# Stick-breaking attention layer on one core: q's second token half of each pair projected inside the pair itself, k's second half last

## The chip, the core and the metric

One Trainium2 chip, one of its cores. The time is device microseconds of one execution; the median of 3 runs of the kernel before is 1277.12 us (1275.8 to 1277.52). TensorE is called PE in the profile's rows, VectorE DVE, ScalarE ACT, GpSimd POOL, SyncE SP.

## The reference: what is computed

One encoder layer (DEPTH = 1, 1024 tokens, model width 1024, 16 heads of 64, float32): RMSNorm, stick-breaking attention, residual, RMSNorm, SwiGLU feed-forward, residual. The part that the change touches:

```python
q, k, v = jnp.split(h @ w_qkv, 3, axis=-1)
for blk in range(seq // Q_BLOCK):                     # blocks of 128 query tokens
    z = einsum('bhqd,bhkd->bhqk', q[t0:t1], k[:t1]) * scale
    log_stay = where(before, log_sigmoid(-z), 0.0)
    log_pass = cumsum(log_stay, axis=3, reverse=True) - log_stay
    a = where(before, exp(log_sigmoid(z) + log_pass), 0.0)
    outs.append(einsum('bhqk,bhkd->bhqd', a, v[:t1]))
```

## The kernel before, in words

Every float32 product is made from a high and a low part of each operand, in three matmuls: high x high, high x low, low x high. ScalarE writes the high part (a copy with rounding), VectorE or GpSimd the low part (a subtraction), each from the same bank or raw weight.

**First stage** (up to about 47 us). The 8 token tiles are normed, transposed and split into hnT_hi and hnT_lo. Between the tiles' transposes TensorE already projects q and k of pair 0, by `project_first`. A call is one half of a token half: 24 matmuls of 256 columns. `FIRST_ACC` lists the four token halves (k 0, q 1, k 1, q 0), each with a bank; `FIRST_PARTS` says after which tile's transposes which block comes; `FIRST_TILES` which tiles' low halves a block waits for. The last two blocks (k 1 and q 0) come behind tile 7.

**Attention stage** (to about 518 us). The 16 heads are worked in 8 pairs; pair p has 20 slots, one for each chunk of scores. A slot s of TensorE's `step` holds, in this order: the product of A and v for the chunk of 9 slots before (L1711, L1713), the first projection part of the slot (L1637 to L1639), the transposes of A for the chunk of 7 slots before (L1737; in slots 6 and 9 also those of v, L1724), the scores z (L1756, L1757), and the other parts of the slot. The order on each engine is written out by hand; nothing is planned at run time, and the middle six pairs are a loop of two steps.

Scores of slots 0 to 9 use q's first token half (rows "X"), those of slots 10 to 19 the second ("Y"). The scores of slot 0 need the first half of k, those of slot 1 the second. ScalarE makes two sigmoids from each chunk of scores (A, L859, and stay, L861); VectorE scans stay (L1303) and multiplies it into A (L1307) row by row, up to two slots later; the tile `stay` has one copy, so a chunk's sigmoids wait for the rows of the group before. AT_hi (ScalarE) and AT_lo (VectorE, L1200) are the two parts of A's transposes. Both bank pairs, of scores and of transposes, are used in turn, so TensorE's transposes wait for the low half of two before, and its product with v for that of two slots before.

**Projections within a pair.** A part is one k-tile (of 8) of a token half (of 2) of v, k or q: three 512-column matmuls into one of two banks `ACCB`. `PARTS_UPTO` says how many parts are done before each slot. In pair p they are: v of p, then k of p + 1, then q of p + 1, 16 parts each, halves 0 and 1 in turn; 12 parts in each 5 slots. When a half is complete, ScalarE copies its high parts (`qk_hi`, two copies for k, four for q; v goes through `vT` and a transpose), and VectorE subtracts the low parts (`qk_lo`, L1258), which frees the bank (`acc_free`). `VT_SLOT`, `K_SLOT` and `Q_SLOT` say in which slot that stands in ScalarE's and VectorE's order; q's second half is taken in slot 0 of the next pair. `acc_full`, `acc_hi` and `acc_free` count the halves in the order in which they are made.

**Weights.** Each 128-column unit (512 KB) comes by SyncE's queue into one of two raw buffers, when the unit two before has been split. `SPLIT_SLOT` says in which slot ScalarE copies its high part (`split_hi`, L745) and GpSimd makes the low part (`split_lo`, L1088), into the buffer whose projections are done.

**The last pair** (p = 7, proj=False) projects only v: 16 parts, done by slot 6. Then a tail finishes the last products with v and multiplies by w_o (L1685 to L1687). The feed-forward behind it is not touched.

Each engine's `step(0, first=True)` is pair 0: no products with v before slot 9, no transposes of A before slot 7. There all 7 parts of slots 0 to 2 stand before the scores of slot 0.

## Time and profile before

| | |
|---|---|
| median of 3 runs | 1277.12 us (1275.8 to 1277.52) |
| the profiled execution | 1279.53 us |
| its span, first to last instruction | 1277.4 us |
| mean granted TensorE clock | 0.993 of full |
| busy, whole span | PE 1238.0 (97%), DVE 955.7 (75%), ACT 648.6 (51%), POOL 509.3 (40%) |
| chain that ended last | PE 89%, DVE 5%, POOL 2% |

The busy shares are means over stages with different limits. In the timelines a row is: start (us from the span's start), length, engine, line of the kernel, operation, what it writes and reads, shape, count, and in brackets the idle time of that engine just before, with what ended it. Lengths of neighbouring rows overlap a little, since an instruction's end is recorded after the next has begun; the distance between starts is what a step costs.

### The profile page before, as it was taken

What the parts mean: (1) busy time and instruction counts of PE and PEld (TensorE: products, weight loads), DVE (VectorE), ACT (ScalarE), POOL (GpSimd) and SP (SyncE); (2) the same over time, 40 slices, a digit from 0 to 9 for tenths busy, and PEclk for the clock granted to TensorE, in tenths of its full rate; (3) what the DMA queues carried; (4) which work ended last, traced back from release to release, by engine and by line L of the source; (5) the groups of instructions that cost most, each with busy time, mean ns of one, the idle gap of its engine ahead of it and who ended that gap; (6) DMA issues with size and microseconds to landing.
All of it is one profiled execution on the core that took longest, in us unless ns stands there. A gap on an engine that the chain in (4) does not pass through costs nothing.

```text
span 1277.4 us, 17934 instructions
## 1 busy us (share of the span) xinstructions
PE 1238.0 (97%) x6288; PEld 1045.7 (82%) x6288; DVE 955.7 (75%) x1088; ACT 648.6 (51%) x1205; POOL 509.3 (40%) x394
## 2 busy tenths in 40 slices
PE   6999999999999997799989999999999999999997
PEld 6888888888888886687878888888888888888886
DVE  7699899898999899746768666667666677585557
ACT  5677777777767677434443223223223334554443
POOL 2110111101011000046447677666667666574443
PEclk9999999999999999899999999999999999999999
DMA  5110101000000000432414534534544438986643
GB/s 214 34 34 18 34 18 34 32 18 33 17 33 18 32 17 1 149 100 99 135 59 177 190 138 151 187 127 164 182 153 150 176 124 300 337 282 194 197 132 132
DMA packets 58748, 147.51 MB, mean 115 GB/s; under 512 B 5168, under 2 KB 5168, under 8 KB 58672
## 3 DMA queue, kind: packets, MB, share of 16 engines
q1 hardware_dynamic: 58096, 144.46, 32.8%
q10 hardware_dynamic: 576, 2.10, 0.5%
q8 instruction: 40, 0.66, 0.2%
q14 instruction: 36, 0.29, 0.1%
HBM read 106.43 MB, written 40.11 MB: 115 GB/s over the span
## 4 chain that ended last, share of the span: by engine, by line
PE 89%; DVE 5%; POOL 2%; ACT 1%; DMA 1%; issue 1%; SPq 0%; DVEq 0%; POOLq 0%; ACTq 0%
PE bank L1818 11%; PE bank L1820 11%; PE bank L1822 11%; PE bank L1637 7%; PE bank L1638 6%; PE bank L1639 6%; PE bank L1898 5%; PE bank L1900 5%; PE bank L1899 5%; PE bank L1737 4%; PE bank L1711 3%; PE bank L1713 3%; PE bank L1757 3%; PE bank L1756 2%; PE bank L1685 1%; PE bank L1686 1%
## 5 line engine op out<-in xcount | busy, mean ns | idle before, releaser
L1088 POOL TENSOR_TENSOR w_lo<-raw,w_hi 128x1024 fp32r<-128x1024 f32 x21 | 51.8, 2468 | 368.7 <-ACT w_hi L745 368.7
L1303 DVE TENSOR_TENSOR_SCAN stay<-stay,diag_one 128x256 f32<-128x256 f32 (+7 forms) x128 | 180.0, 1407 | 3.7 <-ACT stay L861 3.7
L1487 DVE TENSOR_TENSOR wl<-wraw,wh 128x512 fp32r<-128x512 f32 x77 | 107.1, 1418 | 70.6 <-ACT wh L1017 70.6
L753 ACT ACTIVATE AT_hi<-bank 128x512 fp32r<-128x512 f32 (+1 forms) x160 | 89.0, 557 | 135.9 <-PE bank L1737 135.2
L1128 POOL TENSOR_TENSOR wl<-tl,wh 128x512 fp32r<-128x512 f32 x63 | 93.9, 1491 | 123.8 <-DVE t2f L1416 94.0
L1182 POOL TENSOR_TENSOR hl<-raw,hh 128x512 fp32r<-128x512 f32 x77 | 111.1, 1458 | 79.0 <-ACT hh L1015 79.0
L1818 PE MATMUL bank<-S_hi,wh 128*128 128x512 f32 x348 | 135.7, 390 | 1.6 <-POOL wl L1128 1.6
L1822 PE MATMUL bank<-S_hi,wl 128*128 128x512 f32 x348 | 135.4, 389 | 0.0
L1820 PE MATMUL bank<-S_lo,wh 128*128 128x512 f32 x348 | 135.4, 389 | 0.0
L1637 PE MATMUL bank<-hnT_hi,w_hi 128*128 128x512 f32 x336 | 134.2, 399 | 0.0
L1638 PE MATMUL bank<-hnT_lo,w_hi 128*128 128x512 f32 x336 | 132.2, 393 | 0.0
L1639 PE MATMUL bank<-hnT_hi,w_lo 128*128 128x512 f32 x336 | 131.9, 393 | 0.0
L1200 DVE TENSOR_TENSOR AT_lo<-bank,AT_hi 128x512 fp32r<-128x512 f32 (+1 forms) x160 | 100.4, 628 | 28.3 <-ACT AT_hi L753 27.0
L1898 PE MATMUL bank<-wh,hh 128*128 128x512 f32 x308 | 119.8, 389 | 0.0
L1899 PE MATMUL bank<-wl,hh 128*128 128x512 f32 x308 | 119.8, 389 | 0.0
L1900 PE MATMUL bank<-wh,hl 128*128 128x512 f32 x308 | 119.8, 389 | 0.0
L956 ACT ACTIVATE wh<-tl 128x512 fp32r<-128x512 f32 x63 | 39.5, 627 | 155.5 <-DVE tl L1416 155.5
L1307 DVE TENSOR_TENSOR A<-A,stay 128x256 f32<-128x256 f32 (+7 forms) x128 | 108.4, 857 | 0.1
L1818 PE MATMUL bank<-A_hi,wh 128*128 128x512 f32 x272 | 106.0, 390 | 0.0
L1822 PE MATMUL bank<-A_hi,wl 128*128 128x512 f32 x272 | 105.8, 389 | 0.0
L1820 PE MATMUL bank<-A_lo,wh 128*128 128x512 f32 x272 | 105.8, 389 | 0.0
L1120 POOL TENSOR_TENSOR wl<-raw,wh 128x512 fp32r<-128x512 f32 x67 | 100.0, 1508 | 7.0 <-ACT wh L960 7.0
(166 smaller groups left out, 3059.3 us busy)
## 6 DMA issues: line engine op xcount, KB each, us to landing
raw<-in_units SPq DMA_DIRECT2D x76, 512.0 KB, 4.0
raw<-hops SPq DMA_DIRECT2D x77, 256.0 KB, 3.5
wdr<-in_units SPq DMA_DIRECT2D x22, 512.0 KB, 6.2
wsums<-wdT SPq DMA_DIRECT2D x11, 1024.0 KB, 4.9
hops<-S SPq DMA_DIRECT2D x11, 1024.0 KB, 4.9
wraw<-wsums SPq DMA_DIRECT2D x44, 256.0 KB, 3.4
hops<-H SPq DMA_DIRECT2D x11, 768.0 KB, 3.3
wraw<-in_units SPq DMA_DIRECT2D x33, 256.0 KB, 3.9
```

What stands on the lines that cost most here:

```text
L1182: nc.gpsimd.tensor_tensor(slot[n % NG][1][:, :], hraw[:, n % RAWS, :], slot[n % NG][0][:, :].bitcast(F32), ALU.subtract).then_inc(hl_ready, 1)
L1303: nc.vector.tensor_tensor_scan(st, st, diag_one[:, 0:w], 0.0, ALU.mult, ALU.add).then_inc(scan_done, 1)
L1307: nc.vector.tensor_tensor(a, a, st, ALU.mult).then_inc(row_done, 1)
L1637: nc.tensor.matmul(out_ap, wh, hi, start=(kt == 0), stop=False)
L1638: nc.tensor.matmul(out_ap, wh, lo, start=False, stop=False)
L1639: mm = nc.tensor.matmul(out_ap, wl, hi, start=False, stop=(kt == KT - 1))
L1818: nc.tensor.matmul(dst[:, :], w_h, left_hi[:, kt, :], start=(start and kt == 0), stop=False, skip_group_check=True)
L1820: nc.tensor.matmul(dst[:, :], w_h, left_lo[:, kt, :], start=False, stop=False, skip_group_check=True)
L1822: mm = nc.tensor.matmul(dst[:, :], w_l, left_hi[:, kt, :], start=False, stop=(kt == 3), skip_group_check=True)
L1898: nc.tensor.matmul(dst, hh[:, rows_], w_h[:, :], start=start, stop=False, skip_group_check=True)
L1899: nc.tensor.matmul(dst, hh[:, rows_], w_l[:, :], start=False, stop=False, skip_group_check=True)
L1900: return nc.tensor.matmul(dst, hl[:, rows_], w_h[:, :], start=False, stop=stop, skip_group_check=True)
```

## The change

Pair 0 enters the attention stage with k and the first half of q only; q's second half of a pair is projected in that pair. The order of halves in pair p becomes q 1 of p, v 0, v 1, then k 0, q 0 and k 1 of p + 1; in pair 0 v 0, v 1, q 1, k 0, q 0, k 1. `ACC_SEQ` holds that order, and `PARTS_UPTO` has two tables: pair 0 has one part a slot in slots 1 and 2 (8 in slot 0), the other pairs 3, 3, 2, 3, 3, 2, 3, 3, 2, 2, 3, 2, 3, 2, 2, 3, 2, 3, 2, 0; in slot 9 all parts stand before the scores. q's weights therefore stay in their buffer to the next pair. q's second half is taken in slot 3 (in pair 0 in slot 9), k's halves in slots 13 and 19, q's first half in slot 16, and the splits stand in slots 3, 9 and 19. The scores of slot 1 wait for k's second half, those of slot 10 for q's. The last pair has 24 parts (q 1 and v).

```diff
@@ -133,20 +133,35 @@
     return t_slot_of_step + s - T_LAG
-ACC_OFF = {"v": 0, "k": 2, "q": 4}
+ACC_SEQ = {False: [("q", 1), ("v", 0), ("v", 1), ("k", 0), ("q", 0), ("k", 1)],
+           True: [("v", 0), ("v", 1), ("q", 1), ("k", 0), ("q", 0), ("k", 1)]}
 UNIT_OFF = {"v": 0, "k": 1, "q": 2}
-SPLIT_SLOT = {1: "v", 8: "k", 14: "q"}
-VT_SLOT = {5: 0, 8: 1}
-K_SLOT, Q_SLOT = {10: 0, 14: 1}, 17
+SPLIT_SLOT = {3: "v", 9: "k", 19: "q"}
+SPLIT_AFTER = {"v": 1, "k": 3, "q": 6}
+VT_SLOT = {False: {6: 0, 9: 1}, True: {2: 0, 8: 1}}
+K_SLOT, Q_SLOT, Q1_SLOT = {13: 0, 19: 1}, 16, {False: 3, True: 9}
 WO_SPLIT = {16: 0, 18: 1}
 WO_SPLIT_TAIL = {2: (2, 3), 4: (4, 5), 6: (6, 7)}
-PARTS_UPTO = [12 * (s // 5) + (0, 2, 4, 7, 9)[s % 5] for s in range(SLOTS + 1)]
+PARTS_UPTO = {False: [0, 3, 6, 8, 11, 14, 16, 19, 22, 24, 26, 29, 31, 34, 36, 38, 41, 43, 46, 48, 48],
+              True: [0, 8, 9, 10, 12, 14, 16, 18, 21, 24, 26, 29, 31, 34, 36, 38, 41, 43, 46, 48, 48]}
 def acc_base(p):
-    return 4 if isinstance(p, int) and p == 0 else 10 + 6 * (p - 1)
+    return 3 if isinstance(p, int) and p == 0 else 9 + 6 * (p - 1)
+def acc_at(first, kind, c):
+    return ACC_SEQ[first].index((kind, c))
+def hi_base(p):
+    return 3 if isinstance(p, int) and p == 0 else 7 + 4 * (p - 1)
 def unit_base(p):
@@ -154,9 +169,9 @@
     return 2 if isinstance(p, int) and p == 0 else 5 + 3 * (p - 1)
-def step_units(p, kind):
-    return acc_base(p) + ACC_OFF[kind], unit_base(p) + UNIT_OFF[kind]
+def unit_of(p, kind, c=0):
+    return unit_base(p) - 1 if (kind, c) == ("q", 1) else unit_base(p) + UNIT_OFF[kind]
 def unit_parity(par, first, kind):
@@ -166,17 +181,23 @@
 def fill_parts(s, first):
-    upto = PARTS_UPTO[s + 1]
-    if first and s < 3:
-        upto = PARTS_UPTO[3]
-    parts = [("vkq"[n // 16], n % 16 // 8, n % 8)
-             for n in range(PARTS_UPTO[3] if first and s in (1, 2) else PARTS_UPTO[s], upto)]
-    return (parts, []) if first and s == 0 else (parts[:1], parts[1:])
-ACC_END = acc_base(PAIRS - 1) + 2
+    upto = PARTS_UPTO[first]
+    parts = [ACC_SEQ[first][n // 8] + (n % 8,) for n in range(upto[s], upto[s + 1])]
+    return (parts, []) if first and s == 0 or s == 9 else (parts[:1], parts[1:])
+def qk_slot(s, first, proj, tail):
+    if tail:
+        return []
+    if s == Q1_SLOT[first]:
+        return [("q", 1)]
+    if not proj:
+        return []
+    return [("k", K_SLOT[s])] if s in K_SLOT else [("q", 0)] if s == Q_SLOT else []
+ACC_END = acc_base(PAIRS - 1) + 3
 WO_UNIT = unit_base(PAIRS - 1) + 1
 T_TRANS = T_START + T_PER_STEP * PAIRS
 T_END = T_TRANS + NT + 20
@@ -196,11 +217,11 @@
 Z_ALL = SLOTS * PAIRS
-FIRST_ACC = [("k", 0), ("q", 1), ("k", 1), ("q", 0)]
-FIRST_PARTS = {1: [(0, 0)], 3: [(3, 0)], 4: [(0, 1)], 5: [(1, 0)], 6: [(2, 0)], 7: [(1, 1)], NT: [(2, 1), (3, 1)]}
-FIRST_TILES = [(2, 4), (4, 6), (6, 8), (2, 8)]
+FIRST_ACC = [("k", 0), ("k", 1), ("q", 0)]
+FIRST_PARTS = {1: [(0, 0)], 3: [(2, 0)], 4: [(0, 1)], 6: [(1, 0)], NT: [(1, 1), (2, 1)]}
+FIRST_TILES = [(2, 4), (6, 8), (2, 8)]
@@ -767,9 +788,9 @@
                 nc.scalar.activation(junk_s[:, :], acc[:, t, :], ACT.Square,
                                      accum_out=ss[:, t:t + 1]).then_inc(sq_done, 1)
                 if t == 1:
-                    split_hi(0, 0, 0, 16)
+                    split_hi(0, 1, 0, 16)
                 if t == 3:
-                    split_hi(1, 1, 1, 16)
+                    split_hi(1, 0, 1, 16)
                 if t == 5:
                     split_hi(2, FIRST_V_SLOT, 0, 32)
                 if t:
@@ -794,9 +815,9 @@
             def split_next(p, par, first, kind):
-                index, n = step_units(p, kind)
+                n = unit_of(p, kind)
                 slot = 1 - unit_parity(par, first, kind)
-                act.wait_ge(acc_full, index)
+                act.wait_ge(acc_full, acc_base(p) + (0 if first and kind == "v" else SPLIT_AFTER[kind]))
                 split_hi(n + 1, slot, slot, raw_count(n + 1, slot))
             def split_wo(j):
@@ -825,12 +846,12 @@
             def step(p, par, first=False, proj=True, slots=SLOTS):
                 tail = slots < SLOTS
                 for s in range(slots):
-                    if s in VT_SLOT and not tail:
-                        c = VT_SLOT[s]
-                        act.wait_ge(acc_full, acc_base(p) + c + 1)
-                        act.wait_ge(acc_free, acc_base(p) + c)
-                        nc.scalar.activation(vT[:, :], ACCB[c][:, :],
+                    if s in VT_SLOT[first] and not tail:
+                        at = acc_at(first, "v", VT_SLOT[first][s])
+                        act.wait_ge(acc_full, acc_base(p) + at + 1)
+                        act.wait_ge(acc_free, acc_base(p) + at)
+                        nc.scalar.activation(vT[:, :], ACCB[at % 2][:, :],
                                              ACT.Copy).then_inc(acc_free, 1)
                     for n, kind, at in t_slot(s):
                         g = t_index(p, n)
@@ -861,12 +882,9 @@
                         nc.scalar.activation(stay[:, 1 + c0:1 + e1], ZB[s % 2][:, 0:e1 - c0],
                                              ACT.Sigmoid, scale=-Z_SCALE).then_inc(sig_done, 1)
-                    if s == 0 and not first and not tail:
-                        qk_hi(acc_base(p) - 1, "q", par, 1, ACCB[1])
-                    if proj and s in K_SLOT and not tail:
-                        qk_hi(step_units(p, "k")[0] + K_SLOT[s], "k", 1 - par, K_SLOT[s], ACCB[K_SLOT[s]])
-                    if proj and s == Q_SLOT and not tail:
-                        qk_hi(step_units(p, "q")[0], "q", 1 - par, 0, ACCB[0])
+                    for kind, c in qk_slot(s, first, proj, tail):
+                        at = acc_at(first, kind, c)
+                        qk_hi(acc_base(p) + at, kind, 1 - par, c, ACCB[at % 2])
                     if s in O_COPY and not (first and O_COPY[s][0] < 0):
                         dp, group = O_COPY[s]
@@ -1105,7 +1123,7 @@
                     if proj and s in SPLIT_SLOT:
                         kind = SPLIT_SLOT[s]
                         slot = 1 - unit_parity(par, first, kind)
-                        split_lo(step_units(p, kind)[1] + 1, slot, slot)
+                        split_lo(unit_of(p, kind) + 1, slot, slot)
             step(0, 0, first=True)
             with pool.Fori(0, PAIRS // 2 - 1) as i:
@@ -1235,11 +1253,11 @@
             tile_hn(0)
             tile_hn(1)
             tile_lo(0)
-            first_lo(0, 0)
+            first_lo(0, 1)
             tile_lo(1)
             tile_hn(2)
             tile_hn(3)
-            first_lo(1, 1)
+            first_lo(1, 0)
             tile_lo(2)
             for t in range(4, NT):
                 tile_hn(t)
@@ -1260,14 +1278,13 @@
             for n, (kind, c) in enumerate(FIRST_ACC):
                 qk_lo(n + 1, kind, 0, c, FIRST_ACC_B[n])
+            HI_AT = [("q", 1), ("k", 0), ("q", 0), ("k", 1)]
             def projections(p, par, s, first, proj):
-                if s == 0 and not first:
-                    qk_lo(4 * p + 4, "q", par, 1, ACCB[1])
-                if proj and s in K_SLOT:
-                    qk_lo(4 * p + 4 + K_SLOT[s] + 1, "k", 1 - par, K_SLOT[s], ACCB[K_SLOT[s]])
-                if proj and s == Q_SLOT:
-                    qk_lo(4 * p + 4 + 3, "q", 1 - par, 0, ACCB[0])
+                for kind, c in qk_slot(s, first, proj, False):
+                    qk_lo(hi_base(p) + HI_AT.index((kind, c)) + 1, kind, 1 - par, c,
+                          ACCB[acc_at(first, kind, c) % 2])
             def o_add(p, group):
@@ -1610,11 +1627,12 @@
             def project_first(n, b):
                 kind, c = FIRST_ACC[n]
-                slot = "kq".index(kind)
+                unit = "kq".index(kind)
+                slot = 1 - unit
                 first_col = (0, 6 * P)[b] if (kind, c) == ("q", 0) else 2 * P * ((1 if kind == "q" else 2 * c) + b)
                 cols = slice(first_col, first_col + 2 * P)
                 dst = FIRST_ACC_B[n][:, 2 * P * b:2 * P * (b + 1)]
-                pe.wait_ge(w_ready, slot + 1)
+                pe.wait_ge(w_ready, unit + 1)
                 pe.wait_ge(t_lo, 2 * FIRST_TILES[n][b])
                 for kt in range(KT):
                     wh = w_hi[slot][:, kt * P:(kt + 1) * P]
@@ -1662,14 +1680,16 @@
             def fill(p, par, first, parts, proj):
                 for kind, c, kt in parts:
-                    if proj or kind == "v":
-                        index, n = step_units(p, kind)
-                        if c == 0 and kt == 0:
+                    if proj or (kind, c) == ("q", 1) or kind == "v":
+                        at, n = acc_at(first, kind, c), unit_of(p, kind, c)
+                        if kt == 0:
                             pe.wait_ge(w_ready, n + 1)
-                        if kt == 0:
-                            pe.wait_ge(acc_free, index + c - 1)
-                        slot = FIRST_V_SLOT if first and kind == "v" else unit_parity(par, first, kind)
-                        project_tiles(kind, c, slot, range(kt, kt + 1), ACCB[c])
+                            pe.wait_ge(acc_free, acc_base(p) + at - 1)
+                        if (kind, c) == ("q", 1):
+                            slot = 0 if first else 1 - unit_parity(par, first, "v")
+                        else:
+                            slot = FIRST_V_SLOT if first and kind == "v" else unit_parity(par, first, kind)
+                        project_tiles(kind, c, slot, range(kt, kt + 1), ACCB[at % 2])
             def wo_part(t, c, j):
@@ -1719,7 +1739,7 @@
                         g = t_index(p, n)
                         if kind == "v" and not tail:
                             pe.wait_ge(t_lo, g - 1)
-                            pe.wait_ge(acc_free, acc_base(p) + 1 + at)
+                            pe.wait_ge(acc_free, acc_base(p) + acc_at(first, "v", at) + 1)
                             for q in range(4):
                                 mm = nc.tensor.transpose(TB[(n - T_LAG) % 2][:, q * P:(q + 1) * P],
                                                          vT[:, q * P:(q + 1) * P], ident[:, :])
@@ -1743,8 +1763,10 @@
                         z = SLOTS * p + s
                         if s == 0:
                             pe.wait_ge(acc_free, acc_base(p) - (0 if first else 1))
+                        if s == 1 and not first:
+                            pe.wait_ge(acc_free, acc_base(p))
                         if s == SLOTS // 2:
-                            pe.wait_ge(acc_free, acc_base(p))
+                            pe.wait_ge(acc_free, acc_base(p) + acc_at(first, "q", 1) + 1)
                         if not (isinstance(z, int) and z < 2):
                             pe.wait_ge(sig_done, z - 1)
                         kk = k_tile(h, par)
```

## Rows read from the trace of the kernel before

**Rows 1.** Windows: us, busy PE, PEld, DVE, ACT, POOL; granted clock, DMA share, GB/s.
```profile
100.00:400.00 300.00, 300.00 (x1767) 259.27 (x1767) 272.65 (x328) 215.59 (x413) 35.97 (x15) 1.00 0.08 27
490.00:513.00 23.00, 16.80 (x117) 14.16 (x115) 22.94 (x30) 18.35 (x37) 0.00 (x0) 1.00 0.02 4
587.20:593.20 6.00, 6.00 (x24) 4.91 (x25) 3.98 (x3) 4.20 (x9) 3.09 (x5) 0.72 0.35 82
```

**Rows 2.** Timeline, TensorE, first stage: start, length, line, operation, [idle before].
```profile
37.27 1.04 PE L1649 MATMUL bank<-ident,hn_s 128*128 128x128 f32 x8
...
46.86 0.47 PE L1637 MATMUL bank<-hnT_hi,AT_hi 128*128 128x512 f32 x1
...
51.75 0.39 PE L1756 MATMUL bank<-k_a,q_hi 128*128 128x512 f32 x1
...
53.54 0.50 PE L1756 MATMUL bank<-k_a,q_hi 128*128 128x512 f32 x1 [0.72 <-ACT stay L861]
```

**Rows 3.** Timeline, VectorE, first stage.
```profile
31.63 1.28 DVE L1200 TENSOR_TENSOR hnT_lo<-bank,hnT_hi 128x512 fp32r<-128x512 f32 x2
...
38.54 1.29 DVE L1200 TENSOR_TENSOR hnT_lo<-bank,hnT_hi 128x512 fp32r<-128x512 f32 x2 [2.46 <-ACT hnT_hi L753]
```

**Rows 4.** Timeline, TensorE, first score matmuls of some slots, pairs 6 and 7.
```profile
404.84 0.48 PE L1756 MATMUL bank<-k_a,q_hi 128*128 128x512 f32 x1
...
429.17 0.42 PE L1756 MATMUL bank<-k_b,q_hi 128*128 128x384 f32 x1
...
453.23 0.36 PE L1756 MATMUL bank<-k_b,q_hi 128*128 128x256 f32 x1
...
455.89 0.42 PE L1756 MATMUL bank<-k_b,q_hi 128*128 128x384 f32 x1
...
462.05 0.42 PE L1756 MATMUL bank<-k_b,q_hi 128*128 128x384 f32 x1
...
465.27 0.48 PE L1756 MATMUL bank<-k_a,q_hi 128*128 128x512 f32 x1
...
468.04 0.48 PE L1756 MATMUL bank<-k_a,q_hi 128*128 128x512 f32 x1
```

**Rows 5.** Timeline, VectorE, pairs 6 and 7.
```profile
432.73 0.69 DVE L1200 TENSOR_TENSOR V<-bank,V 128x512 fp32r<-128x512 f32 x1 [0.83 <-ACT V L753]
...
457.30 1.74 DVE L1303 TENSOR_TENSOR_SCAN stay<-stay,diag_one 128x768 f32<-128x768 f32 x1
...
460.09 1.39 DVE L1258 TENSOR_TENSOR q_lo<-bank,q_hi 64x512 fp32r<-64x512 f32 x2 [1.05 <-ACT q_hi L788]
...
461.52 0.69 DVE L1200 TENSOR_TENSOR AT_lo<-bank,AT_hi 128x512 fp32r<-128x512 f32 x1
...
466.11 0.80 DVE L1307 TENSOR_TENSOR A<-A,stay 128x640 f32<-128x640 f32 x1
...
466.82 0.55 DVE L1200 TENSOR_TENSOR AT_lo<-bank,AT_hi 128x384 fp32r<-128x384 f32 x1
...
490.52 0.68 DVE L1200 TENSOR_TENSOR V<-bank,V 128x512 fp32r<-128x512 f32 x1
```

**Rows 6.** Timeline, TensorE, behind the longest gap of its transposes.
```profile
587.18 1.69 PE L1804 MATMUL bank<-ident,acc 128*128 128x128 f32 x8 [3.05 <-DVE A_lo L1200]
```

**Rows 7.** DMA issues: count, KB each, median us to landing.
```profile
raw<-in_units SPq DMA_DIRECT2D x76, 512.0 KB, 4.0
```

**Rows 8.** Timeline, GpSimd, pair 6.
```profile
451.58 2.40 POOL L1088 TENSOR_TENSOR w_lo<-raw,w_hi 128x1024 fp32r<-128x1024 f32 x1 [17.35 <-ACT w_hi L745]
```

**Rows 9.** Timeline, VectorE, while that instruction runs.
```profile
452.33 0.69 DVE L1200 TENSOR_TENSOR AT_lo<-bank,AT_hi 128x512 fp32r<-128x512 f32 x1
452.94 1.86 DVE L1303 TENSOR_TENSOR_SCAN stay<-stay,diag_one 128x384 f32<-128x384 f32 x1
```

**Rows 10.** Timeline, ScalarE, pair 6.
```profile
448.74 0.59 ACT L786 ACTIVATE k_a<-bank 64x512 fp32r<-64x512 f32 x1
...
463.71 0.59 ACT L813 ACTIVATE acc<-bank 64x512 f32 x1
```

## The prediction, made before the change was run

> **What bounds the kernel now.** I read the page's busy table first, then the stretches of the attention stage, then TensorE's order of work. The stretch from 100 to 400 us shows TensorE without a gap and VectorE at 91% [rows 1]: the middle pairs are bound by TensorE. The last pair is not: from 490 to 513 us VectorE is busy 22.9 of 23 us and TensorE 16.8 [rows 1]. So work that leaves the start and arrives in the last pair goes from a place where TensorE may bind to one where it may be free. Whether it does is a matter of the steps around it.
>
> **Prices.** The first 7 parts (a part is one k-tile of a token half, three 512-column matmuls) go from 46.86 to 51.75 [rows 2]: 0.70 us a part. The number of parts is the same before and after; only their places differ.
>
> **The start.** It loses q's second half, two blocks of 24 matmuls. One group of transposes and three such blocks take 37.27 to 46.86 [rows 2], 9.59 us; with the 1.04 of the transposes' record, or some 0.2 less where ends overlap, a block is 2.9, so 5.8 us of TensorE goes. What is late next is VectorE's low halves. The first block of k's second half needs tiles 4 and 5, whose low halves run from 31.63 to 32.91 [rows 3]; with its 2.9 us the transposes of tile 7 start at 35.8 instead of 37.27, 1.45 earlier. The low halves of tile 7 then end at 38.4 instead of 39.83 [rows 3], and two blocks remain: 44.3 or so against 46.86. **The start gains 2.4 us.** Bounds: nothing (another chain holds tile 7 where it was) and the whole 5.8. The two copies and subtractions of q's second half go with it; they were not last. In the first slots of pair 0 parts now stand between the scores; the wait of 0.72 us at 53.54 [rows 2] may go, or another of that size come, so I price it at nothing.
>
> **The middle of pair 0.** There q's second half follows v: its parts end in slot 8, ScalarE makes its high parts in slot 9 behind the sigmoids, VectorE its low part behind that, and TensorE's scores of slot 10 wait for it. The same sequence stands in slot 17 of the kernel before: scores at 455.89, subtraction at 460.09 (VectorE idle for 1.05, waiting for ScalarE), next instruction at 461.52 [rows 4, 5]. So the half is ready 4.20 + 1.43 = 5.63 us after a slot's scores. TensorE comes to the next slot's scores with one part between after 2.66 - 0.70 = 1.96 us (slot 16 to 17 with two parts [rows 4]). It waits 3.7 us, with everything behind it in order. Bounds 2.5 to 4.5. A gap of 3.05 us [rows 6] was followed by 6 us at a mean granted clock of 0.72 [rows 1], a mixture of 1.2 and 2.4 GHz, so 0.28 x 6 = 1.7 us more. **Pair 0 costs 5.4 us.**
>
> **From pair to pair.** k's second half now ends in slot 18; ScalarE takes it in slot 19, VectorE behind all of slot 19's rows, and the scores of slot 1 wait for it. Count from the scores of slot 16 of a middle pair. TensorE before: 453.23 to 468.04, 14.81 us with 12 parts [rows 4]. After there are 10 parts (2, 3, 1, 1, 3 in the five stretches, where 2, 3, 2, 3, 2 stood): 14.81 - 1.40 = 13.41. VectorE: q's first half is now taken in slot 16, so by the 5.63 us above it is free for slot 17's work at 5.63. Then a low half (0.5) and a scan (1.74) [rows 5]: 7.85. Slots 18 and 19 took 461.52 to 466.82 without a pause, 5.30 [rows 5]: 13.15. Then k's two subtractions, of the same shape as q's, 1.43: 14.58. TensorE waits 1.15 us, in each of the 7 passages: **8.0 us.** Bounds: nothing (VectorE 1.2 us faster than this count) and 3.75 each (the rival below). Behind the waiting scores stand TensorE's parts and transposes of slots 1 and 2, and nothing off TensorE makes up for it, since it binds the rest of the pair.
>
> The moved splits of weights: ScalarE's copies and GpSimd's subtractions now come in slots 3, 9 and 19 instead of 1, 8 and 14. Each result is needed three slots later at the earliest, and the weights' transfers (4.0 us to landing [rows 7]), which SyncE starts behind a split, have a third of a pair. Their number is unchanged. GpSimd's 2.40 us [rows 8] may hold up VectorE in slots 4 and 10; what VectorE makes there TensorE needs two slots later, some 6 us, so I price them at nothing as long as VectorE isn't held up in slot 19.
>
> In a GpSimd subtraction's time VectorE's scan of 384 columns took 1.86 us, more than the scan of 768 with 1.74, while a subtraction that reads a bank took 0.69 [rows 5, 8, 9]. The Trainium skill (SBUF — State Buffer, section "SBUF: two separate sides") states why: the two engines' second port pair is a lock, and whoever starts first keeps it for the whole instruction while the other blocks. The trace agrees as far as that scan goes; by the rule the order in slot 19 decides, which is the first rival.
>
> **The last pair.** It now has 24 parts instead of 16, all by slot 8. From the scores of slot 0 to those of slot 8 a middle pair takes 404.84 to 429.17, 24.33 us with 19 parts [rows 4]; with 22 it is 26.4, and slot 9's low half of v, from which VectorE is never free again, follows 3.56 later as in the middle pair [rows 4, 5]: 30.0. Before it came 490.52 - 465.27 = 25.25 after slot 0 [rows 4, 5]. VectorE's own work in between is unchanged, so it idles there instead, and what follows is VectorE's queue as before. **4.7 us.** Bounds: nothing (VectorE has a backlog that covers the parts) and 5.6 (8 parts in full).
>
> **Sum.** -2.4 + 3.7 + 1.7 + 8.0 + 4.7 = +15.7 us. The profiled execution took 1279.53 us, 2.1 around its span of 1277.4 and 2.4 above the median of 1277.12; the sum made against it gives 1295.2, and the median 1292.8.
>
> **Rivals.** *GpSimd first in slot 19.* VectorE's last multiply of slot 19 starts 466.11 - 461.52 = 4.59 after slot 18's start [rows 5], at 12.44 in the count above. GpSimd's subtraction for v: scores of slot 19 at 462.05 - 453.23 - 0.70 = 8.12 [rows 4], the high copies of k 1.66 behind them (462.05 to 463.71 [rows 4, 10]), then 2.84 to GpSimd's start (448.74 to 451.58 [rows 8, 10]): 12.62. The margin is 0.2 us. If GpSimd comes first, the multiply starts at its end, 12.62 + 2.40 = 15.0 [rows 8], k is ready at about 17.2, and TensorE waits 3.75 us seven times: 18 us more, 1311. For it: the small margin. Against it: the multiply is ahead on the rows' own count.
>
> *k in time.* VectorE gets to k's second half earlier than counted, for the idle 1.05 us at 460.09 [rows 5] shows that it isn't short of time on average; then the 8.0 fall away: 1284.8. Against it: from slot 16 on the count has no idle time left to use.
>
> *The last pair hides its parts.* The 4.7 fall away: 1288.1. Against it: VectorE's work up to slot 9 is unchanged, so it can't fill 30 us that before took 25.
>
> *VectorE is the bound of the whole stage* (the other side). TensorE's busy time is modelled, and its parts may fill holes that VectorE leaves; then moved parts and waits on them cost nothing as long as VectorE's queue has no hole, and the earlier start remains, with the 0.72 us that the scores wait at 53.54 [rows 2]: -3.1, 1274.0. For it: VectorE at 91% [rows 1]. It decides from the point where VectorE has no idle time in slots 0 to 8 of the last pair; against it speaks the idle 1.05 us in a middle pair [rows 5].
>
> *Nothing comes of it* (starts, passages and last pair even out): 1277.
>
> **How the numbers follow.** Forecast 0.67, with 1288 to 1298 as its own range; GpSimd first 0.10; k in time 0.09; last pair hidden 0.04; VectorE the bound 0.06; nothing 0.04. The range from 1283 to 1300 holds the forecast, k in time and the hidden last pair, 0.80; it leaves out 1311, 1274 and 1277. A measurement of this kernel can tell about 0.2%, 2.6 us, from no change. Slower by more: 0.67 + 0.10 + 0.09 + 0.04 = 0.90; within it 0.04; faster 0.06.
>
> **What would show it.** The first scores of pair 0 about 1.7 us earlier than 51.75 with one part more ahead of them. In TensorE's waits, one of 3 to 4 us at slot 10 of pair 0 behind VectorE's q_lo, and seven of about 1.15 us at slot 1 behind its k low half; 3.7 there would be GpSimd's lock. The spacing of middle pairs 61.6 us instead of 60.43 (404.84 to 465.27 [rows 4]). VectorE idle by some 5 us in slots 0 to 8 of the last pair. The prediction fails if the pairs' spacing stays at 60.4, or if the last pair is no longer than before.

## The result, and the profile after

The changed kernel takes 1293.0 us (median of 4 runs, 1292.5 to 1293.62); the kernel before, beside it, 1276.46 (1275.01 to 1277.52). The ratio is 1.0126, with a 95% interval from 1.0114 to 1.0138: slower, by about 16 us. A second comparison, on another chip, gave 1.0109 [1.0092, 1.0126]; the experiments' ratios, each to the kernel before on its own chip, are set against that one, where 0.001 is 1.28 us. By the intervals such a difference of two ratios is known to some 3 us only, so a count in the traces, described below, stands beside it.

The page after, spans and busy time:

```profile
span 1290.8 us, 17917 instructions
PE 1240.8 (96%) x6264; PEld 1046.8 (81%) x6264; DVE 953.3 (74%) x1088; ACT 648.9 (50%) x1205; POOL 510.6 (40%) x394
```

TensorE's busy time has risen by only 2.8 us, VectorE's has fallen by 2.4. So most of it isn't added work but waiting. TensorE's waits from 55 to 530 us say for what (line waiting, engine and line waited for: us in total, times, longest):

```profile
PE bank L1778 <- DVE k_b L1276: 6.1, 7, 0.9
PE bank L1731 <- DVE AT_lo L1218: 4.3, 5, 1.2
PE bank L1778 <- DVE q_lo L1276: 3.2, 1, 3.2
PE bank L1757 <- DVE A L1324: 1.0, 2, 0.6
PE bank L1744 <- ACT vT L854: 0.6, 1, 0.6
```

The first and third rows are the two waits that the forecast names. The second stands in the last pair behind slot 9, where TensorE waited for the same low halves before (5.6 us there). The windows show where TensorE lost its full stretch (columns as in [rows 1]): it was busy 300 of 300 us before, and now 294.9; VectorE has fallen with it, from 272.65 to 265.77.

```profile
74.60:78.00 3.40, 3.37 (x8) 2.69 (x9) 3.25 (x3) 1.21 (x3) 1.94 (x1) 0.51 0.11 18
100.00:400.00 300.00, 294.90 (x1731) 254.17 (x1730) 265.77 (x320) 210.39 (x403) 37.49 (x15) 1.00 0.08 27
```

TensorE's timeline after holds every step of the sum. Its rows answer to [rows 2] and [rows 4]: the start, the first part (44.05) and the first scores (49.61); pair 0's slots 9 and 10; pair 1's first scores (104.39); the scores of slots 0 and 1 of two pairs, with slots 5 and 6; slot 16; slots 8 and 9 of the last pair; w_o. Here and in the other timelines the rows between those shown are left out.

```profile
29.23 1.94 PE L1667 MATMUL bank<-ident,hn_s 128*128 128x128 f32 x16
32.50 0.36 PE L1640 MATMUL bank<-hnT_hi,w_hi 128*128 128x256 f32 x1 [1.33 <-DVE hnT_lo L1218]
38.14 0.36 PE L1640 MATMUL bank<-hnT_hi,w_hi 128*128 128x256 f32 x1 [1.66 <-DVE hnT_lo L1218]
44.05 0.47 PE L1655 MATMUL bank<-hnT_hi,AT_hi 128*128 128x512 f32 x1
49.61 0.39 PE L1778 MATMUL bank<-k_a,q_hi 128*128 128x512 f32 x1
...
69.17 0.36 PE L1778 MATMUL bank<-k_b,q_hi 128*128 128x256 f32 x1
74.63 0.80 PE L1778 MATMUL bank<-k_a,q_hi 128*128 128x512 f32 x1 [3.15 <-DVE q_lo L1276]
...
104.39 0.48 PE L1778 MATMUL bank<-k_a,q_hi 128*128 128x512 f32 x1
...
413.07 0.48 PE L1778 MATMUL bank<-k_a,q_hi 128*128 128x512 f32 x1
417.64 0.50 PE L1778 MATMUL bank<-k_a,q_hi 128*128 128x512 f32 x1 [0.87 <-DVE k_b L1276]
430.42 0.48 PE L1778 MATMUL bank<-k_b,q_hi 128*128 128x512 f32 x1
433.56 0.65 PE L1744 MATMUL bank<-ident,vT 128*128 128x128 f32 x4
433.98 0.47 PE L1778 MATMUL bank<-k_b,q_hi 128*128 128x512 f32 x1
464.79 0.36 PE L1778 MATMUL bank<-k_b,q_hi 128*128 128x256 f32 x1
474.79 0.48 PE L1778 MATMUL bank<-k_a,q_hi 128*128 128x512 f32 x1
479.36 0.50 PE L1778 MATMUL bank<-k_a,q_hi 128*128 128x512 f32 x1 [0.87 <-DVE k_b L1276]
...
502.11 0.42 PE L1778 MATMUL bank<-k_b,q_hi 128*128 128x384 f32 x1
504.44 0.63 PE L1744 MATMUL bank<-ident,vT 128*128 128x128 f32 x4 [0.59 <-ACT vT L854]
...
533.76 0.76 PE L1705 MATMUL bank<-hnT_hi,o_hi_t 128*128 128x512 f32 x1 [5.57 <-DVE o_lo_t L1307]
```

And VectorE's and GpSimd's work in slot 19 of pair 6, and the low half of v that ends slot 9 of the last pair, which answers to [rows 5]:

```profile
475.95 1.22 DVE L1320 TENSOR_TENSOR_SCAN stay<-stay,diag_one 128x512 f32<-128x512 f32 x1
477.08 0.80 DVE L1324 TENSOR_TENSOR A<-A,stay 128x640 f32<-128x640 f32 x1
477.91 0.69 DVE L1276 TENSOR_TENSOR k_a<-bank,k_a 64x512 fp32r<-64x512 f32 x1
478.61 0.69 DVE L1276 TENSOR_TENSOR k_b<-bank,k_b 64x512 fp32r<-64x512 f32 x1
...
505.80 0.69 DVE L1218 TENSOR_TENSOR V<-bank,V 128x512 fp32r<-128x512 f32 x1 [0.90 <-ACT V L774]
```

```profile
477.42 2.69 POOL L1106 TENSOR_TENSOR w_lo<-raw,w_hi 128x1024 fp32r<-128x1024 f32 x1 [26.98 <-ACT w_hi L766]
```

For differences between kernels I count in each trace from the transposes of tile 5 (after 29.23, before 29.78), a point that the change leaves alone, to the first matmul with w_o, where the attention stage is over (after 533.76, before 518.46):

```profile
29.78 1.03 PE L1649 MATMUL bank<-ident,hn_s 128*128 128x128 f32 x8
...
102.63 0.48 PE L1756 MATMUL bank<-k_a,q_hi 128*128 128x512 f32 x1
...
518.46 0.77 PE L1685 MATMUL bank<-hnT_hi,o_hi_t 128*128 128x512 f32 x1 [5.57 <-DVE o_lo_t L1290]
```

That is 504.53 us after and 488.68 before: **+15.85**. The two profiled executions differ by only 13.4 (1290.8 and 1277.4), since the one of before lost some 2 us more in the feed-forward, which the change doesn't touch; the medians differ by 16.5.

### The profile page after: what moved, and what is told of

It reads as the page before. It is cut to its first block, busy times and chain, and to the rows that moved or that the text cites. A ratio compares the mean times of both kernels' runs of the same rounds, so it can differ in the third digit from the quotient of the medians.

```text
span 1290.8 us, 17917 instructions
## 1 busy us (share of the span) xinstructions
PE 1240.8 (96%) x6264; PEld 1046.8 (81%) x6264; DVE 953.3 (74%) x1088; ACT 648.9 (50%) x1205; POOL 510.6 (40%) x394
## 4 chain that ended last, share of the span: by engine, by line
PE 77%; DVE 10%; issue 5%; ACT 5%; POOL 2%; DMA 0%; DVEq 0%; ACTq 0%; SPq 0%; POOLq 0%
PE bank L1840 11%; PE bank L1844 11%; PE bank L1842 11%; PE bank L1920 5%; PE bank L1921 5%; PE bank L1922 5%; PE bank L1655 4%; PE bank L1656 4%; PE bank L1657 4%; DVE stay L1320 4%; PE bank L1757 3%; PE bank L1778 2%; PE bank L1731 2%; PE bank L1733 2%; PE bank L1779 2%
## 5 line engine op out<-in xcount | busy, mean ns | idle before, releaser
L1655 PE MATMUL bank<-hnT_hi,w_hi 128*128 128x512 f32 x344 | 137.5, 400 | 0.0
L1656 PE MATMUL bank<-hnT_lo,w_hi 128*128 128x512 f32 x344 | 135.6, 394 | 0.0
L1657 PE MATMUL bank<-hnT_hi,w_lo 128*128 128x512 f32 x344 | 135.3, 393 | 0.0
L1324 DVE TENSOR_TENSOR A<-A,stay 128x256 f32<-128x256 f32 (+7 forms) x128 | 101.8, 805 | 0.1
```

Source lines behind the costliest of these rows:

```text
L1655: nc.tensor.matmul(out_ap, wh, hi, start=(kt == 0), stop=False)
L1656: nc.tensor.matmul(out_ap, wh, lo, start=False, stop=False)
L1657: mm = nc.tensor.matmul(out_ap, wl, hi, start=False, stop=(kt == KT - 1))
```

## The experiments

**The whole of it again** (e10, run last). The changed kernel, unedited. The labels e1 to e12 are those by which the expectations name the runs.

> The changed kernel itself, once more, beside the runs of the kernel before that the experiments e1 to e9 were compared with. Theory: its ratio is the one of the first comparison, 1.0126 (1.0114 to 1.0138), so that the experiments' ratios may be subtracted from it. Rival: on this chip the kernel before stands nearer to the change (its median here is 1278.0 against 1276.5 before), ratio 1.0105 to 1.011, and every experiment's gain is 2 us smaller than the difference of ratios says, as the traces of e1, e3, e6 and e8 have it.

1290.33 us, ratio 1.0109 [1.0092, 1.0126]; the count to w_o is 504.14. The cost is there again, with the rival's ratio and not the 1.0126 of the theory. The rival's reason doesn't hold: the run fell on yet another chip, the kernel before took 1276.81 beside it, nearly as at first, and the changed kernel 2.7 us less than at first.

**The passages** (e1). In the pairs behind pair 0 two parts of slot 1 are done in slot 0, ahead of the scores that wait:

```diff
-PARTS_UPTO = {False: [0, 3, 6, 8, 11, ...
+PARTS_UPTO = {False: [0, 5, 6, 8, 11, ...
```

> The changed kernel with one number of the parts table changed: slot 0 of pairs 1 to 7 has 5 parts instead of 3, slot 1 one instead of 3; all else, and the sum of work, as it is. Theory (TensorE waits at slot 1 for k's second half, 1.1 us from the change's own trace, 4.57 us from slot 0's to slot 1's scores against 3.47 without a wait, in 7 passages, and that wait is lost time): two more parts, 1.4 us, stand ahead of the waiting scores, the wait is gone and 7 x 1.1 = 7.7 us come back: 1285.3 us against 1293.0, middle pairs 60.6 us apart instead of 61.73. Rival (VectorE bounds the stage, and the wait is only where that shows): the wait moves elsewhere and the time stays at 1293, pairs 61.7 apart.

1287.84 us, 1.0070 [1.0056, 1.0084]: 5.0 us less by ratio, 5.27 by the count. All seven waits are gone; they are what these 5 us were. The miss is in the spacing, 60.92 us instead of the 60.6 expected: the step from slot 2 to 3 became 0.35 us longer, with no wait listed for it, and that from slot 5 to 6 is as long as in the changed kernel.

**Pair 0** (e2). Q's second half ready two slots sooner (more parts ahead):

```diff
-VT_SLOT = {False: {6: 0, 9: 1}, True: {2: 0, 8: 1}}
-K_SLOT, Q_SLOT, Q1_SLOT = {13: 0, 19: 1}, 16, {False: 3, True: 9}
+VT_SLOT = {False: {6: 0, 9: 1}, True: {2: 0, 7: 1}}
+K_SLOT, Q_SLOT, Q1_SLOT = {13: 0, 19: 1}, 16, {False: 3, True: 7}
-              True: [0, 8, 9, 10, 12, 14, 16, 18, 21, 24, 26, ...
+              True: [0, 8, 10, 12, 15, 18, 21, 24, 24, 24, 26, ...
```

> The changed kernel with pair 0 alone re-timed: its 24 parts of v and q's second half end in slot 6 instead of slot 8 (slots 7 and 8 have none), v's second copy and q's high and low parts stand in slot 7 instead of slots 8 and 9. Theory (slot 10 of pair 0 loses 3.4 us to the wait for q's low part and 1.7 us to the clock behind it): both go, 1293.0 - 5.1 = 1287.9 us; no wait of over 1 us at slot 10 of pair 0, granted clock 1.00 there; the seven waits at slot 1 stay. Rival (the stall is made up for later, since VectorE catches up in it): 1293.

1290.39 us, 1.0099 [1.0083, 1.0114]: 1.3 us by ratio, 3.09 by the count, of the 5.1 expected. The wait at slot 10 is gone, and another has come one slot sooner, where no parts were left:

```profile
69.74 0.66 PE L1757 MATMUL bank<-ident,A 128*128 128x128 f32 x4 [2.42 <-DVE AT_lo L1218]
```

ScalarE's four copies for q's half now stand ahead of the copy of A's transposes that VectorE, and so TensorE, needs, and VectorE's low half of q ahead of that of the transposes. The stall has moved. Ratio and count may differ because the profiled execution is the fastest of the four (1287.65 us, granted clock 0.995; the others 1289.7 to 1291.86, 0.991 to 0.993).

**Both edits at once** (e12).

> The edits of the two retimings together (5 parts in slot 0 of pairs 1 to 7; pair 0's q ready in slot 7). Theory: the terms add, 1293.0 - 7.7 - 5.1 = 1280.2 us, still above the kernel before by the last pair's 4.7 less the start's 2.3 and some half a microsecond in each further place. Rival (one wait behind several causes): less than the sum, 1283 or more.

1285.22 us, 1.0052 [1.0038, 1.0066]: 7.3 us by ratio, 7.0 by the count; near the sum of the two (8.4 by the count), not the 12.8 that was expected, for the reason just given. Its moved stall is of the same length, 2.43 us at 70.91, but here half clock follows it (0.50 from 72.0 to 74.5), which in the run above it doesn't: the step from slot 9 to 10 behind it takes 3.63 us instead of 2.07, 1.6 us more, about what is missing to the sum.

**Pair 0 with its parts spread** (e6). As in e2, and with parts for slots 8 to 12 too, three of them in slot 8, ahead of the moved stall:

```diff
-              True: [0, 8, 10, 12, 15, 18, 21, 24, 24, 24, 26, 29, 31, 34, 36, ...
+              True: [0, 8, 10, 12, 15, 18, 21, 24, 24, 27, 29, 31, 33, 34, 36, ...
```

> The changed kernel with pair 0 re-timed a second way: q's second half ready in slot 7 as in the run before (e2), but k's first three parts brought into slot 8 (parts before each slot from 8 on: 24, 27, 29, 31, 33, 34), so that TensorE has 2.1 us of work in the place where it then waited 2.4 us for the low half of slot 8's transposes. Theory (a stall is worth what TensorE has no work for): no wait of over 0.6 us in pair 0 and no fall of the clock, 5.0 us less than the changed kernel: ratio 1.0126 - 0.0039 = 1.0087 to the kernel before (some 1288 against 1276.5). Rival (VectorE's queue is late by itself there): the wait only moves on by a slot and stays near 2.4 us: ratio 1.010 as in e2.

1286.72 us, 1.0066 [1.0053, 1.0079]: 5.5 us by ratio, 4.15 by the count; 5.0 were expected. The longest waits of slots 8 to 12 are now 0.54 and 0.57 us, and the clock stays up:

```profile
70.57 0.66 PE L1757 MATMUL bank<-ident,A 128*128 128x128 f32 x4 [0.54 <-DVE AT_lo L1218]
77.01 0.50 PE L1655 MATMUL bank<-hnT_hi,w_hi 128*128 128x512 f32 x1 [0.57 <-POOL w_lo L1106]
```

```profile
70.00:78.00 8.00, 6.88 (x44) 5.94 (x44) 8.00 (x8) 4.92 (x10) 3.25 (x1) 1.00 0.02 3
```

**The last pair without most of q's second half** (e3).

```diff
+                    if not proj and kind == "q" and 0 < kt < KT - 1:
+                        continue
```

> The changed kernel, but in the last pair q's second half is made of 2 of its 8 k-tiles only (6 parts, 18 matmuls of 512 columns, are left out; every copy, subtraction and wait stays). Theory (slots 0 to 8 of the last pair are bound by TensorE, and VectorE idles there): 6 x 0.70 = 4.2 us come back, 1288.8 us. Rival (VectorE's queue hides the parts of the last pair): 1293.

1291.96 us, 1.0102 [1.0087, 1.0117], 0.4 us less by the count: a miss, 4.2 were expected. The six parts stood in slots 0 to 2, where TensorE waits for k's half; without them it waits longer (2.09 us instead of 0.87), and works at half clock behind the wait, where the step from slot 2 to 3 takes 4.43 us instead of 2.77:

```profile
479.31 0.50 PE L1780 MATMUL bank<-k_a,q_hi 128*128 128x512 f32 x1 [2.09 <-DVE k_b L1276]
```

```profile
481.00:484.00 3.00, 3.00 (x10) 2.16 (x10) 2.94 (x6) 1.70 (x4) 0.00 (x0) 0.50 0.58 175
```

So it says nothing against the price of the parts; it took them out beside a wait that fills their place. The next takes them out where there is none.

**The last pair without most of v's second half** (e9; slots 6 to 8).

```diff
+                    if not proj and (kind, c) == ("v", 1) and 0 < kt < KT - 1:
+                        continue
```

> The changed kernel, but in the last pair v's second half is made of 2 of its 8 k-tiles only (6 parts in slots 6 to 8 are left out; copies, subtractions and waits stay). Theory (from slot 3 to slot 9 of the last pair TensorE binds; e3 left parts out in slots 0 to 2, where the wait for k's second half took their place): V's second low half comes 6 x 0.70 = 4.2 us earlier after the pair's start, 26.8 instead of 31.0 us, and so does the end: ratio 1.0126 - 0.0033 = 1.0093. Rival (VectorE's queue binds the last pair anyway): 31.0 and ratio 1.0126.

1286.47 us, 1.0066 [1.0051, 1.0081], its runs lying apart (1285.05 to 1290.66). In its trace the low half of v starts 27.7 us behind the pair's first scores (502.84 - 475.14), against 31.0 in the changed kernel: 3.3 us of the 4.2 expected:

```profile
502.84 0.68 DVE L1218 TENSOR_TENSOR V<-bank,V 128x512 fp32r<-128x512 f32 x1
```

From the pair's first scores to w_o it takes 55.64 us (530.78 - 475.14) against 58.97, so these 3.3 us all reach w_o: most of the parts' time does stand on the path. Where the other 0.9 stays is open. The whole count to w_o is only 2.28 less, because pair 0, which the edit leaves alone, is 1.1 us longer in this execution: behind the same wait of 3.15 us half clock lasted longer, and the step from slot 10 to 11 took 6.04 us instead of 4.88.

```profile
78.00:79.00 1.00, 1.00 (x5) 0.90 (x5) 0.00 (x0) 0.00 (x0) 0.00 (x0) 0.50 0.38 152
```

This is 4.1 to 5.1 us behind the wait; the changed kernel was at 1.00 from 3.4 us behind it on (78.00 to 79.00). By ratio 5.5 us came back.

**The start** (e4). The kernel before, with two of the 8 k-tiles of q's second half in its first stage:

```diff
-                for kt in range(KT):
+                for kt in range(KT) if (kind, c) != ("q", 1) else (0, KT - 1):
```

> The kernel before, but in the first stage q's second half is made of 2 of its 8 k-tiles only (36 matmuls of 256 columns are left out, 36 x 0.12 = 4.3 us of TensorE; copies, subtractions and waits stay). Theory (with less to do TensorE waits for the low halves of tiles 5 and 7): the attention stage starts 2.3 us earlier and no more, 1274.2 us against 1276.5. Rival (TensorE bounds the first stage to its end): 4.3 us, 1272.2.

1275.12 us, 0.9977 [0.9967, 0.9987]: 2.9 us less by ratio, 2.31 by the count. From tile 5's transposes to the first part it takes 14.82 us, exactly what the changed kernel takes (44.05 - 29.23). TensorE waits for the low halves at 31.86 and 37.51 (0.64 and 0.96 us); the chain that binds is the tiles', as forecast. The 4.3 us of TensorE that go here and the 5.8 that go by the change gain the same; the rest stays hidden behind that chain.

**GpSimd ahead of VectorE in slot 19** (e5). The split of the next weights before the high copies of k:

```diff
+                    if proj and s == 19:
+                        split_next(p, par, first, SPLIT_SLOT[s])
                     ...
-                    if proj and s in SPLIT_SLOT:
+                    if proj and s in SPLIT_SLOT and s != 19:
```

> The changed kernel with one ScalarE copy moved: in slot 19 the high copy of v's weights stands ahead of k's two high copies instead of behind them. Theory (GpSimd's subtraction and VectorE's scans and multiplies of two SBUF tiles exclude each other, and who starts first keeps the way): GpSimd starts some 1.9 us earlier, at 475.57 in the change's own trace, ahead of VectorE's scan of 475.95, which waits until 477.97; k's low part is ready 1.95 us later, seven times: 13.6 us, 1306.6 us, waits at slot 1 of about 3 us. Rival (no exclusion that matters): k's high copies come 1.05 us later but still ahead of VectorE's need, 1293.

1316.35 us, 1.0294 [1.0280, 1.0308]: 23.6 us more by ratio, 25.0 by the count; 13.6 were expected. GpSimd now starts 0.36 us ahead of VectorE's scan, and the scan takes 3.13 us instead of 1.22:

```profile
495.57 2.40 POOL L1108 TENSOR_TENSOR w_lo<-raw,w_hi 128x1024 fp32r<-128x1024 f32 x1 [25.16 <-ACT w_hi L766]
```

```profile
495.93 3.13 DVE L1322 TENSOR_TENSOR_SCAN stay<-stay,diag_one 128x512 f32<-128x512 f32 x1
```

The waits at slot 1 have nearly the expected size, 7 x 1.9 = 13.4 us; what the expectation left out is the half clock behind them:

```profile
306.17 0.79 PE L1780 MATMUL bank<-k_a,q_hi 128*128 128x512 f32 x1 [2.78 <-DVE k_b L1278]
```

```profile
306.10:309.50 3.40, 3.33 (x8) 2.66 (x9) 3.31 (x6) 1.08 (x2) 0.00 (x0) 0.50 0.00 0
```

The pairs stand 65.1 us apart on average, 3.4 more than in the changed kernel: 1.9 of longer wait (2.8 against 0.87), and in the pairs before the last the step from slot 1 to 2 takes 4.67 to 4.94 us where it took 3.34, 1.3 to 1.6 more; in the last pair it takes 6.20.

**The split of slot 3 one slot later** (e8).

```diff
-SPLIT_SLOT = {3: "v", 9: "k", 19: "q"}
+SPLIT_SLOT = {4: "v", 9: "k", 19: "q"}
```

> The changed kernel with the first weight split of a pair (ScalarE's copy and GpSimd's subtraction for k) in slot 4 instead of slot 3, where it stands behind the four copies of q's second half. Theory (in the change's trace slot 5 to 6 takes 3.56 us against 3.17 in the kernel before with as many parts, since ScalarE and VectorE are late from slot 3 on): most of 0.39 us in each of 6 pairs, 2.3 us less, ratio 1.0108, pairs 61.35 apart instead of 61.73. Rival (q's four copies alone make them late): 61.7 apart, ratio 1.0126.

1290.97 us, 1.0099 [1.0084, 1.0113]: within its interval no gain; the pairs stand 61.51 us apart, 0.22 less than in the changed kernel, where 0.38 was expected. The stretch from slot 5 to 6 is back at 3.20 us (429.67 to 432.87), but the next is longer by 0.15; what was held there is told below.

**All three retimings** (e7: the first edit, the spread parts of pair 0, and the split).

> The changed kernel with all three retimings: 5 parts in slot 0, pair 0 as in e6, the split in slot 4. Theory (the terms add): 7.7 + 5.0 + 2.3 us less, ratio 1.0126 - 0.0118 = 1.0008, about 1277.5 against 1276.5: what is left is the last pair's 4.7 less the start's 2.3, and half a microsecond here and there. Rival (the stalls share a cause): ratio above 1.003.

1279.66 us, 1.0013 [1.0004, 1.0022], the pairs 60.69 us apart, the count to w_o 11.2 less than in the changed kernel; by ratio 12.3. Most of what the change costs thus goes once its waits are filled. What is left is 1.7 us by ratio, near the forecast, but 4.65 by the count (493.33 against 488.68): -2.2 at the start, +0.4 to the first scores of pair 1, +1.5 in the six pairs' spacing (60.69 against 60.44) and +5.0 in the last pair (58.19 against 53.19), which no retiming touched. The two figures differ by 3 us. The count leaves out the rest of the kernel, which is alike in all of them and yet differs between executions: from w_o to the end the profiled ones took 754.9 to 758.9 us, this one 755.0 and that of the kernel before 758.9. Why isn't known, so what the order costs at best is known to some 3 us only. No version beat the kernel before while it did the whole work.

## Why the prediction was right

The time came out at 1293.0 against 1292.8. That it agrees to 0.2 us is partly luck: the second comparison gave 1290.33, and in the sum errors of -0.8 in pair 0 and -0.3 in the passages stand against +1.1 in the rest of the pairs. That the terms are right is the better sign. Each by starts in the two traces:

| term | forecast | measured |
|---|---|---|
| start, to the first part | -2.4 | -2.26 (14.82 against 17.08) |
| pair 0, first scores to pair 1 | +5.4 | +4.6 (54.78 against 50.88, with one part of 0.70 moved ahead of them) |
| seven waits at slot 1 | +8.0 | +7.7 (7 x 1.10) |
| the rest of six pairs | 0 | +1.1 (6 x 0.19) |
| last pair, without its wait | +4.7 | +4.66 (31.0 - 1.10 against 25.25) |
| sum | +15.7 | +15.8, and +15.85 counted in one |

**The start.** The low halves of the tiles were late next, as forecast: waits of 1.33 and 1.66 at 32.50 and 38.14. The experiment on the start alone gives the term by itself, -2.31.

**Pair 0.** Slot 9 to slot 10 took 5.46 us where 5.63 were counted, and 1.96 would have been TensorE's own: 3.5 of wait against 3.7. The granted clock was 0.51 for the 3.4 us behind it, and 0.49 x 3.4 is 1.7, as forecast from another gap [rows 6]; by starts it is 1.5 (slot 10 to 11 in 4.88 us, in the middle pairs 3.35). What was priced at nothing moved both ways: the wait of 0.72 at 53.54 [rows 2] is gone, and one of 0.62 has come at 61.48, before the first transposes of A. Set against the kernel before with 0.70 for each part that moved, the first three slots take 1.1 us less and the step to slot 7 takes 0.7 more; with 3.4 of wait (5.46 against 2.07 in the middle pairs) and 1.5 of clock that makes the 4.6. So of the 0.8 by which the term is too large about half stands in these first slots, and the rest in the wait and the clock. That the waits cause it is shown by the spread parts: 4 to 5.5 us came back.

**From pair to pair.** The count from slot 16 said 14.58 us until TensorE has k's half; it took 479.36 - 464.79 = 14.57. The wait costs 4.57 - 3.47 = 1.10 (3.47 is the 2.77 from slot 0 to 1 before [rows 4] and one part more); the trace lists 0.87 of it as idle. The experiment e1 took the waits away and 5 us with them; 2.4 of the 7.7 came back in the longer step from slot 2 to 3.

**GpSimd in slot 19.** The margin was real: VectorE's last multiply started 12.29 us behind slot 16's scores (forecast 12.44), GpSimd's subtraction 12.63 (12.62). VectorE was first, by 0.34 us, and GpSimd's subtraction took 2.69 us instead of 2.40, as in all seven passages. The experiment with GpSimd first, there by 0.36 us ahead of the scan, shows what stood behind this margin: 25.0 us by the count, where the rival had priced 18 for GpSimd ahead of the multiply. The Trainium skill (SBUF — State Buffer, section "SBUF: two separate sides") has the port pair as a lock that the first one keeps; both orders, 2.69 against 2.40 here and 3.13 against 1.22 for the scan there, agree with it.

**The step that was mis-sized: the splits "priced at nothing"** outside slot 19. GpSimd did hold VectorE up in slot 4 of each middle pair, and TensorE needed the result at once:

```profile
428.71 2.40 POOL L1106 TENSOR_TENSOR w_lo<-raw,w_hi 128x1024 fp32r<-128x1024 f32 x1 [10.31 <-ACT w_hi L766]
```

```profile
429.90 3.09 DVE L1320 TENSOR_TENSOR_SCAN stay<-stay,diag_one 128x896 f32<-128x896 f32 x1
432.91 0.53 DVE L1218 TENSOR_TENSOR AT_lo<-bank,AT_hi 128x384 fp32r<-128x384 f32 x1
```

The same scan of 896 columns took 2.01 before, where no GpSimd instruction ran beside it. These are the scan and the scores of slots 5 and 6 there:

```profile
419.29 2.01 DVE L1303 TENSOR_TENSOR_SCAN stay<-stay,diag_one 128x896 f32<-128x896 f32 x1
```

```profile
419.88 0.48 PE L1756 MATMUL bank<-k_b,q_hi 128*128 128x512 f32 x1
423.07 0.47 PE L1756 MATMUL bank<-k_b,q_hi 128*128 128x512 f32 x1
```

After the change it took 3.09 to 3.11 in all six middle pairs, and 2.02 in the last, which has q's four copies but no split; the step from slot 5 to 6 takes 3.21 there. In the rows above it ends 1.1 us late, the low half of the transposes behind it ends at 433.44, and v's transposes, which have the next turn, start at 433.56. The step from slot 5 to 6 takes 3.56 us (433.98 - 430.42) where it took 3.19. The trace names no releaser for that wait; that it is a bank which VectorE empties late is read from the starts. The experiment with the split a slot later bears it out: there the scan takes 2.02 and the step 3.20, and it is the multiply behind that is held (2.77 instead of 1.08):

```profile
428.99 2.02 DVE L1320 TENSOR_TENSOR_SCAN stay<-stay,diag_one 128x896 f32<-128x896 f32 x1
431.36 2.77 DVE L1324 TENSOR_TENSOR A<-A,stay 128x896 f32<-128x896 f32 x1
```

So the price was 0.37 a pair, of which some 0.2 comes back elsewhere in it: the table's 0.19.

**The last pair.** The price follows TensorE's steps: without the wait, slot 0 to slot 8 took 26.2 us (502.11 - 474.79 - 1.10), where 26.4 were counted. The reason given, that VectorE's work in between is unchanged and that it idles instead, holds only in part. These are the stretches from the pair's first scores to v's low half in slot 9, before and after:

```profile
465.27:490.52 25.25, 24.05 (x150) 20.86 (x149) 22.94 (x30) 18.48 (x37) 0.00 (x0) 1.00 0.00 1
```

```profile
474.79:505.80 31.01, 29.55 (x174) 25.28 (x172) 26.32 (x33) 20.69 (x41) 2.69 (x1) 1.00 0.06 18
```

VectorE idled for 4.7 us after, as "some 5" said, but for 2.3 already before. It also worked 3.4 us longer, since k's low half and more of the pair before's rows now come behind those scores. The experiment with q's parts said nothing on the price, that with v's gave 3.3 of the 4.2 us that six parts cost. *VectorE is the bound of the whole stage* falls by this and by the pairs' spacing of 61.73 (61.6 forecast); *k in time* and *last pair hides its parts* by the rows above.

## What to carry to other kernels

To price a moved half, follow it through the three engines that make it ready, in their program order, and set the time of readiness against the time at which the consumer arrives with the work that stands between: here that gave 14.58 for 14.57. Where the consumer binds, the cure is to put some of its own independent work into the gap, and to look what then has no work left: a stall that is shortened at one place tends to come up at the next empty one, as e2 shows. Taking work out beside a wait tells nothing of that work's price.

## What the runs showed of the hardware

After idle gaps of 2.8 to 3.2 us TensorE's granted clock was at half (1.2 GHz) for 3 us and more: behind 3.15 us in the changed kernel, and behind the 2.8 of e5. How long it lasts differs from execution to execution. Seven traces hold the wait at slot 10 of pair 0 as the change made it, 3.14 or 3.15 us; in five of them the step behind it, 3.35 us in the middle pairs, took 4.69 to 4.94 us, in e8 and e9 6.12 and 6.04. The same gap cost 1.3 to 1.6 us in the ones and 2.7 in the others. Waits of 0.9 to 1.7 us were not followed by it (1.00 in the 2.5 to 3 us behind those at 32.50, 38.14 and 108.97). Between them the runs differ: 2.09 (q's parts left out) and 2.43 us (both edits) were followed by half clock, 2.42 us (pair 0 alone) was not, at the same step of the kernel. So a stall of this length may cost half as much again, or nothing, and the length of the gap alone doesn't tell which.
